# Low parts of the weight tiles in the residual phases: subtracted on VectorE instead of GpSimd

## The chip, the cores and the metric

One NeuronCore of one Trainium2 chip runs the whole kernel. The metric is device time in microseconds (us) of one execution; the kernel before takes a median of 3825.16 us over three runs (3824.62 to 3828.6). The engines are called as the profile calls them: PE is TensorE, DVE is VectorE, ACT is ScalarE, POOL is GpSimd, and SP is SyncE, whose queue (SPq) issues nearly all DMAs here.

## What is computed

A trunk of four residual layers over a sequence of 2048 tokens with 1024 features. Each layer normalises its input with a scale and a shift that come from the conditioning vector `c`, sends it through a token mixer, and adds the result back through a gate. A final norm ends it.

```python
cond = jax.nn.silu(c)
for layer in range(DEPTH):                      # 4 layers
    mod = cond @ ada_w[layer] + ada_b[layer]    # 1024 x 3072
    shift, scale, gate = jnp.split(mod[:, None, :], 3, axis=-1)
    h = rms_norm(x, norm_w[layer]) * (1.0 + scale) + shift
    ...                                         # y = mixer(h) @ w_out: recurrence, delta rule, pooling, attention
    x = x + gate * y
return rms_norm(x, final_norm_w)
```

## The kernel before

The tokens are taken in two halves of 1024, and each half passes through all layers before the next starts. Within a half, features lie on the 128 partitions (8 blocks of 128, `KT`) and tokens along the free side, in two chunks of 512 (`NCH`). All big products are computed in float32 accuracy from rounded parts: an operand is split into a high part (rounded to `fp32r`) and a low part (what the rounding left over), and each product is three matmuls, high x high, low x high and high x low (`Weights.multiply`, L192). One product of a 128-column weight tile with 512 tokens is 8 x 3 = 24 matmuls.

A **weight tile** goes through four engines. SP loads it (`load_to`, L157) into one of two raw buffers, ACT rounds it to its high part (`round_to`, L166) in one of three slots, POOL subtracts the high part from the raw tile, which gives the low part (`subtract_to`, L174), and PE multiplies. Three counters tie them together. `w_rounded` tells the subtraction that the high part is there. `w_split` counts the subtractions: PE waits for it before a product, and SP waits for it before it loads a tile into the raw buffer that the subtraction frees, so the load of tile t waits for the subtraction of tile t - 2. `w_projected` counts products: ACT waits for it before it rounds tile t into the slot of tile t - 3.

A **residual phase** (`residual_phase`) stands behind each mixer, four in each half. It multiplies the mixer's output with the output weights in 16 steps, eight blocks of features for chunk 0 (steps 0 to 7) and then for chunk 1 (steps 8 to 15), one weight tile in each step. In step j, DVE waits for product j, adds it to the residual (L651, called x_res here), adds the squares of step j - 1 to a sum (L634), and in steps 8 to 15 scales one block of chunk 0 for the next layer (L591) and, in every second step, subtracts a low part of it (L599). ACT rounds a weight tile, squares the new residual (L716) and rounds the next layer's input (L610, L613). POOL has the other low parts: of the mixer's output (L622) and of the next layer's input (L599). After step 7 and after step 15 PE sums the squares over the partitions (L540), and ACT makes 1/rms from it (L693, L698). Behind the loop DVE, ACT and POOL normalise chunk 1: this is called the tail here. The first products of the next phase run meanwhile. After the last layer of a half the norm is the final one: DVE alone computes it (L586), and PE and DVE turn and stage the output.

Two of the eight residual phases, those behind layers 0 and 1 of the first half, also compute the **modulation** of a later layer (`Modulation`, `late` in the code): 24 pieces of `ada_w` of 512 KB each are loaded by SP (L218) and multiplied and accumulated by DVE, two in each of the steps 3 to 14 (L231, L234). PE sums what was accumulated after steps 7, 11 and 15 (L242). In SP's queue, step j has the load of weight tile j + 2 first and then two pieces, from step 5 on; those two pieces are the ones that DVE uses in its step j - 2. The queue is in order, so a piece is not issued before the weight load ahead of it has had its `w_split`.

The order on each engine is the order in which the code is written; no scheduler moves anything.

Of the kernel before, what the change touches and what calls it, by code (L numbers as in the profile page):

```python
# [4 lines left out]
F32 = mybir.dt.float32  # L5
# [14 lines left out]
SLOTS = 3  # L20
# [105 lines left out]
class Weights:  # L126
# [4 lines left out]
    def __init__(self, core, sources):  # L131
        self.nc, self.sources = core.nc, sources
        self.raw = [core.sb(f"w_raw{i}", [P, KT, P]) for i in range(2)]
        self.hi = [core.sb(f"w_hi{i}", [P, KT, P], F32R) for i in range(SLOTS)]
        self.lo = [core.sb(f"w_lo{i}", [P, KT, P], F32R) for i in range(SLOTS)]
        self.arrived = [core.kept_sem(f"w_arrived{i}") for i in range(2)]
        self.rounded = core.kept_sem("w_rounded")
        self.split = core.kept_sem("w_split")
        self.projected = core.kept_sem("w_projected")
        self.loads, self.rounds, self.subtracts = 0, 0, 0  # L140
        self.tiles, self.products, self.last = 0, 0, {}

    def begin(self, uses):
# [26 lines left out]
    def subtract_to(self, pool, end):  # L170

        for j in range(self.subtracts, min(end, len(self.sources))):
            pool.wait_ge(self.rounded, j + 1)
            self.nc.gpsimd.tensor_tensor(self.lo[j % SLOTS][:, :, :], self.raw[j % 2][:, :, :],  # L174
                                         self.hi[j % SLOTS][:, :, :].bitcast(F32),
                                         ALU.subtract).then_inc(self.split, 1)
            self.subtracts = j + 1

    def multiply(self, pe, out, j, x_hi, x_lo, cols, waits=(), each_k=None):

# [270 lines left out]
def residual_phase(core, A, half, layer, depth):  # L451
# [14 lines left out]
    with ExitStack() as ctx:  # L466
# [158 lines left out]
        @block.vector  # L625
        def _(dve):
            core.enter(dve)

            def add_square(j):
                c, d = steps[j]  # L630
                dve.wait_ge(s_sq, j + 1)
                if d:
                    dve.wait_ge(s_add, j)
                    nc.vector.tensor_tensor(total[c][:, :], total[c][:, :], sq[j % 2][:, :], ALU.add).then_inc(s_add, 1)  # L634
                else:
                    nc.vector.tensor_copy(total[c][:, :], sq[j % 2][:, :]).then_inc(s_add, 1)

            if not ingest:
                for k in range(0, KT, 2):
                    y_low(dve, nc.vector, 0, k)  # L640
            core.fence(dve, engines)
            for j, (c, d) in enumerate(steps):
                if not ingest and c + 1 < NCH and d % 2 == 0:
                    y_low(dve, nc.vector, c + 1, d)
                dve.wait_ge(*projected(j))
                here = x[:, d, cs[c]]
                if ingest:
                    ins = nc.vector.tensor_copy(here, ring[j % 2][:, :])
                else:
                    col = layer * KT + d  # L650
                    ins = nc.vector.scalar_tensor_tensor(here, ring[j % 2][:, :], core.modG[:, col:col + 1],  # L651
                                                         here, op0=ALU.mult, op1=ALU.add)
                ins.then_inc(s_x, 1)
                if j:
                    add_square(j - 1)
                if c > 0 and not ada:
                    norm_dve(dve, c - 1, d)
                if late and 3 <= j <= 14:
                    late.accumulate(dve, 2 * (j - 3), 2 * (j - 2))
            add_square(len(steps) - 1)  # L660
            if ada:
                ada.accumulate(dve, 0, ada.pieces)
                ada.finish(dve)
                for k in range(KT):
                    norm_dve(dve, 0, k)
            for k in range(KT):
                norm_dve(dve, NCH - 1, k)
            if late:
                late.finish(dve)
            if final:  # L670
                for n in range(2 * (HALF // P)):
                    t, g = n // 2, n % 2
                    dve.wait_ge(s_tout, n + 1)
                    if t >= 2 and g == 0:
                        dve.wait_ge(s_out[t % 2], 16 * (t // 2))
                    nc.vector.tensor_copy(stage[t % 2][:, g * CH:g * CH + CH], core.bank[2 + n % 2][:, :])\
                        .then_inc(s_stage, 1)
            core.leave(dve, "dve")
# [53 lines left out]
        def _(pool):  # L732
# [4 lines left out]
                    y_low(pool, nc.gpsimd, 0, k)  # L737
                w.subtract_to(pool, tile0 + 3)
            for j, (c, d) in enumerate(steps):
                if not ingest and j:  # L740
                    w.subtract_to(pool, min(tile0 + j + 3, after))
                if not ingest and c + 1 < NCH and d % 2:
                    y_low(pool, nc.gpsimd, c + 1, d)
                if c > 0 and not ada:
                    norm_pool(pool, c - 1, d)
            if ada:
                for k in range(KT):
                    norm_pool(pool, 0, k)
            w.subtract_to(pool, after)
            for k in range(KT):  # L750
                norm_pool(pool, NCH - 1, k)
            core.leave(pool, "pool")
# [1886 lines left out]
```

## Time and profile before

| what | before |
|---|---|
| median of three runs | 3825.16 us |
| the profiled execution: its time, and its span in the trace | 3826.64 us, 3824.7 us |
| PE busy | 3390.8 us (89%) |
| DVE busy | 2283.8 us (60%) |
| ACT busy | 1531.1 us (40%) |
| POOL busy | 1119.4 us (29%) |
| mean granted clock of PE | 0.934 of full speed |

The span is the time from the first to the last instruction in the trace; 1.9 us of the execution lie around it. Busy shares are averages over phases that are limited by different things, so a change within the residual phases is read in those phases: by tables of busy time over stretches of the span, by the timeline of one engine, and by what ended its idle time.

### The profile page before, as it was taken

How to read it: one execution, taken by the hardware profiler on the slowest of the kernel's cores; microseconds unless marked ns; L12 is line 12 of the kernel's file. 1: busy time of each engine (PE TensorE's matmuls, PEld its weight loads, DVE VectorE, ACT ScalarE, POOL GpSimd, SP SyncE). 2: the span in 40 equal slices, each digit the busy share in tenths (PEclk: the TensorE clock that was granted, in tenths of full speed). 3: DMA queues.
4: the chain of work that ended last, by engine and by line, in shares of the span. 5: the costliest groups of instructions: out<-in, count | busy, mean ns of one | idle time of the engine just before them, and what ended most of it. 6: DMA issues, size and time to landing. Idle time of an engine off the chain costs nothing.

```text
span 3824.7 us, 49542 instructions
## 1 busy us (share of the span) xinstructions
PE 3390.8 (89%) x19143; PEld 2736.8 (72%) x19143; DVE 2283.8 (60%) x3754; ACT 1531.1 (40%) x2443; POOL 1119.4 (29%) x581
## 2 busy tenths in 40 slices
PE   3798789989887999799977988997998889989997
PEld 2576568778785777688765766786888767777876
DVE  5797656974465554455547765578645554555554
ACT  1665355433343313422336655543333431252232
POOL 0322333311133223322332234332211432342232
PEclk6898889999998999899998999999999999999999
DMA  5233425545664112311141112454548321221112
GB/s 189 79 100 109 168 76 143 130 121 138 214 218 164 46 44 61 70 34 35 50 148 32 50 51 68 121 140 120 135 119 302 97 56 36 69 73 34 34 51 88
DMA packets 563255, 383.84 MB, mean 100 GB/s; under 512 B 67162, under 2 KB 529997, under 8 KB 563021
## 3 DMA queue, kind: packets, MB, share of 16 engines
q1 hardware_dynamic: 563021, 380.68, 33.6%
q8 instruction: 152, 2.49, 0.3%
q14 instruction: 82, 0.67, 0.1%
HBM read 299.01 MB, written 80.54 MB: 99 GB/s over the span
## 4 chain that ended last, share of the span: by engine, by line
PE 73%; DVE 11%; DMA 4%; ACT 4%; issue 4%; POOL 2%; SPq 1%; POOLq 0%; ACTq 0%; DVEq 0%
PE bank L192 56%; DMA res_ada<-in_ada_w 2%; DVE dnp_conv L1642 2%; POOL w_lo L174 1%; PE bank L2119 1%; DVE res_ada_sums L234 1%; PE bank L2323 1%; DVE res_sq_total L634 1%; DVE dnp_diag_term L1720 1%; PE bank L2351 1%; DVE dnp_diag_inv L1723 1%; PE bank L1919 1%; ACT res_h L610 1%; PE bank L1343 1%; PE bank L2365 1%
## 5 line engine op out<-in xcount | busy, mean ns | idle before, releaser
L192 PE MATMUL bank<-h_hi,w_hi 128*128 128x512 f32 x3616 | 1482.4, 410 | 117.2 <-DVE h_lo L622 36.0
L192 PE MATMUL bank<-h_lo,w_hi 128*128 128x512 f32 x3616 | 1433.9, 397 | 0.0
L192 PE MATMUL bank<-h_hi,w_lo 128*128 128x512 f32 x3616 | 1432.4, 396 | 0.0
L174 POOL TENSOR_TENSOR w_lo<-w_raw,w_hi 128x1024 fp32r<-128x1024 f32 x292 | 737.9, 2528 | 1578.2 <-ACT w_hi L166 1578.1
L192 PEld LDWEIGHTS bank<-h_hi,w_hi 128*128 128x128 f32 x3616 | 695.7, 192 | 300.4 <-issue 133.1
L192 PEld LDWEIGHTS bank<-h_lo,w_hi 128*128 128x128 f32 x3616 | 696.3, 193 | 150.8 <-issue 12.7
L192 PEld LDWEIGHTS bank<-h_hi,w_lo 128*128 128x128 f32 x3616 | 694.1, 192 | 151.4
L1642 DVE SCALAR_TENSOR_TENSOR dnp_conv<-dnp_raw,dn_conv_w,dnp_conv 128x512 f32<-128x512 f32 x288 | 248.3, 862 | 172.7 <-ACT dnp_conv L1475 165.3
L166 ACT ACTIVATE w_hi<-w_raw 128x1024 fp32r<-128x1024 f32 x292 | 305.5, 1047 | 52.7 <-DMA w_raw<-in_swa_w_in 26.0
L716 ACT ACTIVATE res_sq<-x_res 128x512 f32<-128x512 f32 x160 | 100.5, 629 | 431.3 <-DVE x_res L651 390.6
L651 DVE SCALAR_TENSOR_TENSOR x_res<-bank,mod_gate,x_res 128x512 f32<-128x512 f32 x128 | 95.9, 749 | 263.5 <-PE bank L192 262.4
L599 POOL TENSOR_TENSOR h_lo<-res_h,h_hi 128x512 fp32r<-128x512 f32 x64 | 95.5, 1493 | 257.4 <-ACT h_hi L613 257.4
L2308 POOL TENSOR_TENSOR swa_probs<-swa_probs,swa_tiny 128x1024 f32<-128x1024 f32 x32 | 60.7, 1898 | 369.2 <-DVE swa_tiny L2522 369.2
L1467 ACT ACTIVATE dnp_raw<-bank 128x512 f32<-128x512 f32 x96 | 56.9, 593 | 262.3 <-PE bank L192 257.2
L610 ACT ACTIVATE res_h<-res_h,mod_shift,mod_scale 128x512 f32<-128x512 f32 x128 | 103.6, 809 | 137.8 <-DVE res_h L591 137.1
L591 DVE TENSOR_TENSOR res_h<-x_res,res_rstd 128x512 f32<-128x512 f32 x128 | 113.9, 912 | 66.5 <-ACT res_rstd L698 66.5
L234 DVE SCALAR_TENSOR_TENSOR res_ada_sums<-res_ada,vectors,res_ada_sums 128x1024 f32<-128x1024 f32 x63 | 101.4, 1609 | 57.1 <-DMA res_ada<-in_ada_w 53.8
L929 DVE SCALAR_TENSOR_TENSOR rg_u<-rg_u_in,rg_params,rg_u 128x512 f32<-128x512 f32 x96 | 133.2, 1388 | 3.4
L2495 DVE TENSOR_TENSOR swa_probs<-bank,swa_rel_bias 128x128 f32<-128x128 f32 x128 | 30.9, 282 | 170.8 <-PE bank L2339 170.8
L622 DVE TENSOR_TENSOR h_lo<-y,h_hi 128x512 fp32r<-128x512 f32 x64 | 108.9, 1737 | 37.4 <-ACT h_hi L688 36.4
L634 DVE TENSOR_TENSOR res_sq_total<-res_sq_total,res_sq 128x512 f32<-128x512 f32 x140 | 123.3, 881 | 0.1
L1491 ACT ACTIVATE y<-dnp_conv 128x512 f32<-128x512 f32 x96 | 60.3, 628 | 150.6 <-DVE dnp_conv L1642 150.5
(303 smaller groups left out, 4545.4 us busy)
## 6 DMA issues: line engine op xcount, KB each, us to landing
dnr_in<-dn_planes SPq DMA_DIRECT2D x112, 512.0 KB, 7.8
dn_planes<-y SPq DMA_DIRECT2D x192, 256.0 KB, 2.8
res_ada<-in_ada_w SPq DMA_DIRECT2D x72, 512.0 KB, 5.1
w_raw<-in_dn_w_in SPq DMA_DIRECT2D x64, 512.0 KB, 4.6
w_raw<-in_swa_w_in SPq DMA_DIRECT2D x36, 512.0 KB, 3.8
w_raw<-in_rg_w_in SPq DMA_DIRECT2D x32, 512.0 KB, 4.2
w_raw<-in_rg_w_out SPq DMA_DIRECT2D x32, 512.0 KB, 4.1
w_raw<-in_dn_w_out SPq DMA_DIRECT2D x32, 512.0 KB, 4.2
```

What stands on the lines that cost most here:

```text
L166: self.nc.scalar.activation(self.hi[j % SLOTS][:, :, :], self.raw[j % 2][:, :, :], ACT.Copy).then_inc(self.rounded, 1)
L174: self.nc.gpsimd.tensor_tensor(self.lo[j % SLOTS][:, :, :], self.raw[j % 2][:, :, :], self.hi[j % SLOTS][:, :, :].bitcast(F32), ALU.subtra ...
L192: ins = self.nc.tensor.matmul(out, w[slot][:, k, :], x[:, k, cols], start=(k == 0 and n == 0), stop=(k == KT - 1 and n == 2))
L234: ins = V.scalar_tensor_tensor(acc[:, :], piece[:, :], cond[:, k:k + 1], acc[:, :], op0=ALU.mult, op1=ALU.add)
L591: nc.vector.tensor_tensor(hf[m % NHF][:, :], x[:, k, cs[c]], rstd[:, :], ALU.mult).then_inc(s_t, 1)
L610: nc.scalar.activation(hf[m % NHF][:, :], hf[m % NHF][:, :], ACT.Identity, scale=core.modA[:, col:col + 1], bias=core.modB[:, col:col + 1] ...
L622: alu.tensor_tensor(h_lo[:, k, cs[c]], y[:, k, cs[c]], h_hi[:, k, cs[c]].bitcast(F32), ALU.subtract)\
L634: nc.vector.tensor_tensor(total[c][:, :], total[c][:, :], sq[j % 2][:, :], ALU.add).then_inc(s_add, 1)
L651: ins = nc.vector.scalar_tensor_tensor(here, ring[j % 2][:, :], core.modG[:, col:col + 1], here, op0=ALU.mult, op1=ALU.add)
L716: nc.scalar.activation(sq[j % 2][:, :], x[:, d, cs[c]], ACT.Square).then_inc(s_sq, 1)
L929: ins = V.scalar_tensor_tensor(u[c][:, :], u_in[c][:, k:k + CH], p[:, k:k + 1], u[c][:, :], op0=ALU.mult, op1=ALU.add)
L1642: ins = V.scalar_tensor_tensor(conv[to][:, :], raw[r][:, k:k + CH], tap(par, k, n), conv[to][:, :], op0=ALU.mult, op1=ALU.add)
```

## The change

In the residual phases the subtraction for the low part of a weight tile moves from POOL to DVE. POOL still does it for the first three tiles of each residual phase (two of them in the phase before) and in all other phases. In step j (1 to 15) DVE subtracts tile j + 2, behind the sum of squares and ahead of the norm and of the modulation's pieces, and behind the loop it subtracts the third tile of the next phase, behind the last sum of squares and ahead of the tail. In the last residual phase of the program there are no tiles beyond its own, so there DVE subtracts tiles 3 to 15 alone. Each of these subtractions waits for `w_rounded` of its tile and for the subtraction before it, whichever engine did that. What POOL subtracts next, in the following phase, waits for DVE's last one.

```diff
--- before.py
+++ after.py
@@ -137,7 +137,7 @@
         self.rounded = core.kept_sem("w_rounded")
         self.split = core.kept_sem("w_split")
         self.projected = core.kept_sem("w_projected")
-        self.loads, self.rounds, self.subtracts = 0, 0, 0
+        self.loads, self.rounds, self.subtracts, self.others = 0, 0, 0, 0
         self.tiles, self.products, self.last = 0, 0, {}
 
     def begin(self, uses):
@@ -171,10 +171,19 @@
 
         for j in range(self.subtracts, min(end, len(self.sources))):
             pool.wait_ge(self.rounded, j + 1)
+            if j == self.others:
+                pool.wait_ge(self.split, j)
             self.nc.gpsimd.tensor_tensor(self.lo[j % SLOTS][:, :, :], self.raw[j % 2][:, :, :],
                                          self.hi[j % SLOTS][:, :, :].bitcast(F32),
                                          ALU.subtract).then_inc(self.split, 1)
             self.subtracts = j + 1
+
+    def subtract_on(self, eng, alu, j):
+
+        eng.wait_ge(self.rounded, j + 1)
+        eng.wait_ge(self.split, j)
+        alu.tensor_tensor(self.lo[j % SLOTS][:, :, :], self.raw[j % 2][:, :, :],
+                          self.hi[j % SLOTS][:, :, :].bitcast(F32), ALU.subtract).then_inc(self.split, 1)
 
     def multiply(self, pe, out, j, x_hi, x_lo, cols, waits=(), each_k=None):
 
@@ -653,6 +662,8 @@
                 ins.then_inc(s_x, 1)
                 if j:
                     add_square(j - 1)
+                if not ingest and j and tile0 + j + 2 < after:
+                    w.subtract_on(dve, nc.vector, tile0 + j + 2)
                 if c > 0 and not ada:
                     norm_dve(dve, c - 1, d)
                 if late and 3 <= j <= 14:
@@ -663,6 +674,8 @@
                 ada.finish(dve)
                 for k in range(KT):
                     norm_dve(dve, 0, k)
+            if not ingest and tile0 + len(steps) + 2 < after:
+                w.subtract_on(dve, nc.vector, tile0 + len(steps) + 2)
             for k in range(KT):
                 norm_dve(dve, NCH - 1, k)
             if late:
@@ -737,8 +750,6 @@
                     y_low(pool, nc.gpsimd, 0, k)
                 w.subtract_to(pool, tile0 + 3)
             for j, (c, d) in enumerate(steps):
-                if not ingest and j:
-                    w.subtract_to(pool, min(tile0 + j + 3, after))
                 if not ingest and c + 1 < NCH and d % 2:
                     y_low(pool, nc.gpsimd, c + 1, d)
                 if c > 0 and not ada:
@@ -746,7 +757,10 @@
             if ada:
                 for k in range(KT):
                     norm_pool(pool, 0, k)
-            w.subtract_to(pool, after)
+            if ingest:
+                w.subtract_to(pool, after)
+            else:
+                w.subtracts = w.others = after
             for k in range(KT):
                 norm_pool(pool, NCH - 1, k)
             core.leave(pool, "pool")
```

On DVE, step 13 of the phase behind layer 0 of the first half (with the modulation: `res_1_ada` are the pieces, `res_1_sq_total` the sum of squares, `res_1_h` the scaled residual), before:

```order
L651 SCALAR_TENSOR_TENSOR x_res<-bank,mod_gate,x_res 128x512
L634 TENSOR_TENSOR res_1_sq_total<-res_1_sq_total,res_1_sq 128x512
L591 TENSOR_TENSOR res_1_h<-x_res,res_1_rstd 128x512
L599 TENSOR_TENSOR h_lo<-res_1_h,h_hi 128x512
L234 SCALAR_TENSOR_TENSOR res_1_ada_sums<-res_1_ada,vectors,res_1_ada_sums 128x1024 x2
```

and after:

```order
L660 SCALAR_TENSOR_TENSOR x_res<-bank,mod_gate,x_res 128x512
L643 TENSOR_TENSOR res_1_sq_total<-res_1_sq_total,res_1_sq 128x512
L185 TENSOR_TENSOR w_lo<-w_raw,w_hi 128x1024
L600 TENSOR_TENSOR res_1_h<-x_res,res_1_rstd 128x512
L608 TENSOR_TENSOR h_lo<-res_1_h,h_hi 128x512
L243 SCALAR_TENSOR_TENSOR res_1_ada_sums<-res_1_ada,vectors,res_1_ada_sums 128x1024 x2
```

The subtraction of the weight tile (L185, out `w_lo`) has come in ahead of the norm and of the two pieces; each step has one. Nothing moves in SP's queue.

On DVE, the last step of the same phase and what follows it, before:

```order
L651 SCALAR_TENSOR_TENSOR x_res<-bank,mod_gate,x_res 128x512
L634 TENSOR_TENSOR res_1_sq_total<-res_1_sq_total,res_1_sq 128x512
L591 TENSOR_TENSOR res_1_h<-x_res,res_1_rstd 128x512
L599 TENSOR_TENSOR h_lo<-res_1_h,h_hi 128x512
L634 TENSOR_TENSOR res_1_sq_total<-res_1_sq_total,res_1_sq 128x512
L591 TENSOR_TENSOR res_1_h<-x_res,res_1_rstd 128x512 x2
```

and after:

```order
L660 SCALAR_TENSOR_TENSOR x_res<-bank,mod_gate,x_res 128x512
L643 TENSOR_TENSOR res_1_sq_total<-res_1_sq_total,res_1_sq 128x512
L185 TENSOR_TENSOR w_lo<-w_raw,w_hi 128x1024
L600 TENSOR_TENSOR res_1_h<-x_res,res_1_rstd 128x512
L608 TENSOR_TENSOR h_lo<-res_1_h,h_hi 128x512
L643 TENSOR_TENSOR res_1_sq_total<-res_1_sq_total,res_1_sq 128x512
L185 TENSOR_TENSOR w_lo<-w_raw,w_hi 128x1024
L600 TENSOR_TENSOR res_1_h<-x_res,res_1_rstd 128x512 x2
```

Two subtractions now stand here: one ahead of the last sum of squares, for which PE waits, and one between it and the norm of chunk 1.

On POOL, the start of that phase, before:

```order
L622 TENSOR_TENSOR h_lo<-y,h_hi 128x512 x4
L174 TENSOR_TENSOR w_lo<-w_raw,w_hi 128x1024 x2
L622 TENSOR_TENSOR h_lo<-y,h_hi 128x512
L174 TENSOR_TENSOR w_lo<-w_raw,w_hi 128x1024 x2
L622 TENSOR_TENSOR h_lo<-y,h_hi 128x512
```

and after, the whole of the phase:

```order
L631 TENSOR_TENSOR h_lo<-y,h_hi 128x512 x4
L176 TENSOR_TENSOR w_lo<-w_raw,w_hi 128x1024
L631 TENSOR_TENSOR h_lo<-y,h_hi 128x512 x4
L608 TENSOR_TENSOR h_lo<-res_1_h,h_hi 128x512 x8
L1256 UNCONDITIONAL_BRANCH
```

Before, the weight tiles stood between POOL's low parts of the mixer's output and of the next layer's input; now these follow one another directly, and the last row is already the next phase.

## Rows read from the trace of the kernel before

**Rows 1.** Page: busy time, share of the span and instructions of each engine

```profile
PE 3390.8 (89%) x19143; PEld 2736.8 (72%) x19143; DVE 2283.8 (60%) x3754; ACT 1531.1 (40%) x2443; POOL 1119.4 (29%) x581
```

**Rows 2.** Steps 3 to 15, two phases: length, busy (instructions), clock, DMA

```profile
1135.50:1244.10 108.60, 81.55 (x323) 65.36 (x321) 64.94 (x61) 34.82 (x46) 37.65 (x17) 0.86 0.51 174
2285.30:2354.30 69.00, 66.72 (x290) 53.93 (x289) 38.43 (x37) 33.80 (x46) 35.48 (x17) 1.00 0.31 88
```

**Rows 3.** Waits of SP's queue, 340 to 490 us: total, times, longest

```profile
SPq L157 <- POOL w_lo L174: 106.8, 14, 21.5
```

**Rows 4.** Timeline of SP's queue, first phase with the modulation

```profile
372.35 0.37 SPq L157 DMA_DIRECT2D w_raw<-in_rg_w_out  x1
...
424.20 0.38 SPq L157 DMA_DIRECT2D w_raw<-in_rg_w_out  x1
...
439.93 0.38 SPq L157 DMA_DIRECT2D w_raw<-in_rg_w_out  x1
```

**Rows 5.** Timeline of DVE in the same phase: start, length, idle before

```profile
377.83 0.75 DVE L231 TENSOR_SCALAR res_ada_sums<-res_ada,vectors 128x1024 f32<-128x1024 f32 x1 [3.55 <-DMA res_ada<-in_ada_w]
...
429.34 2.67 DVE L234 SCALAR_TENSOR_TENSOR res_ada_sums<-res_ada,vectors,res_ada_sums 128x1024 f32<-128x1024 f32 x2 [7.86 <-DMA res_ada<-in_ada_w]
...
437.56 0.74 DVE L651 SCALAR_TENSOR_TENSOR x_res<-bank,mod_gate,x_res 128x512 f32<-128x512 f32 x1
...
445.38 3.02 DVE L234 SCALAR_TENSOR_TENSOR res_ada_sums<-res_ada,vectors,res_ada_sums 128x1024 f32<-128x1024 f32 x2 [4.32 <-DMA res_ada<-in_ada_w]
```

**Rows 6.** Groups of one shape: count, busy us, mean ns, idle before

```profile
L174 POOL TENSOR_TENSOR w_lo<-w_raw,w_hi 128x1024 fp32r<-128x1024 f32 x292 | 737.9, 2528 | 1578.2 <-ACT w_hi L166 1578.1
L166 ACT ACTIVATE w_hi<-w_raw 128x1024 fp32r<-128x1024 f32 x292 | 305.5, 1047 | 52.7 <-DMA w_raw<-in_swa_w_in 26.0 <-DMA w_raw<-in_rg_w_in 10.1 <-DMA w_raw<-in_swa_w_out 9.0
L2512 DVE TENSOR_TENSOR swa_probs<-swa_probs,swa_tiny 128x1024 f32<-128x1024 f32 x32 | 39.0, 1217 | 0.0
```

**Rows 7.** Steps 3 to 15 of the first modulation phase, in six stretches

```profile
372.93:404.35 31.42, 22.02 (x96) 17.57 (x94) 22.44 (x18) 8.40 (x12) 15.58 (x7) 0.90 0.65 220
404.35:431.93 27.58, 23.33 (x90) 18.43 (x90) 7.90 (x10) 8.27 (x10) 4.78 (x2) 0.86 0.35 117
431.93:448.31 16.38, 7.18 (x24) 5.48 (x24) 11.85 (x12) 6.04 (x8) 7.05 (x3) 0.72 0.48 167
448.31:459.74 11.43, 11.29 (x41) 9.70 (x42) 7.30 (x8) 3.02 (x4) 4.07 (x2) 0.65 0.55 175
459.74:475.41 15.67, 15.67 (x71) 12.96 (x70) 10.58 (x12) 6.07 (x8) 6.04 (x3) 1.00 0.58 193
475.41:479.85 4.44, 0.61 (x3) 0.18 (x1) 4.33 (x6) 3.02 (x4) 0.00 (x0) 1.00 0.69 224
```

**Rows 8.** Timeline of PE, phase without modulation, product of step 10

```profile
3365.88 0.47 PE L192 MATMUL bank<-h_hi,w_hi 128*128 128x512 f32 x1 [0.77 <-POOL w_lo L174]
```

**Rows 9.** Timeline of DVE, phase without modulation, step 15 and tail

```profile
3080.59 0.75 DVE L651 SCALAR_TENSOR_TENSOR x_res<-bank,mod_gate,x_res 128x512 f32<-128x512 f32 x1 [1.46 <-PE bank L192]
...
3081.85 2.83 DVE L591 TENSOR_TENSOR res_h<-x_res,res_rstd 128x512 f32<-128x512 f32 x1
...
3090.71 1.29 DVE L591 TENSOR_TENSOR res_h<-x_res,res_rstd 128x512 f32<-128x512 f32 x2 [4.83 <-ACT res_rstd L698]
```

**Rows 10.** Timeline of POOL, the same place

```profile
3081.66 2.47 POOL L174 TENSOR_TENSOR w_lo<-w_raw,w_hi 128x1024 fp32r<-128x1024 f32 x1 [3.69 <-ACT w_hi L166]
```

**Rows 11.** Timeline of PE, same place: squares' sum, pooling phase's third product

```profile
3085.94 2.08 PE L540 MATMUL bank<-res_sq_total,ones 128*128 128x512 f32 x2 [5.39 <-DVE res_sq_total L634]
...
3107.72 0.79 PE L192 MATMUL bank<-h_hi,w_hi 128*128 128x512 f32 x1 [6.75 <-ACT pool_u L2145]
```

**Rows 12.** Timeline of ACT, the same tail: norm of the third block

```profile
3096.57 0.82 ACT L610 ACTIVATE res_h<-res_h,mod_shift,mod_scale 128x512 f32<-128x512 f32 x1 [2.20 <-DVE res_h L591]
```

**Rows 13.** Timeline of DVE, the final norm of the first half

```profile
1981.54 7.47 DVE L586 SCALAR_TENSOR_TENSOR x_res<-x_res,vectors,res_rstd 128x512 f32<-128x512 f32 x8 [3.92 <-ACT res_rstd L698]
```

**Rows 14.** Loads of weight tiles, all phases

```profile
DMA to landing us min/median/max: 3.6/4.2/7.7
```

## The prediction

> **What bounds the kernel now.** I read the page first, and in it the share of PE [rows 1]: PE is the engine that most of the kernel waits on, so a change on DVE and POOL counts only where PE is idle. Then I cut the residual phases out and compared the same twelve steps, from x_res of step 3 to x_res of step 15, in a phase with the modulation and in one without [rows 2]. They take 108.6 us in the one and 69.0 us in the other. The reader is to see that in the 69.0 us PE is busy for 66.7 at a granted clock of 1.00, the higher of its two levels (2.4 GHz): six of the eight residual phases run at PE's pace, 5.75 us for a step on average, and DVE (38.4 busy) has room. In the 108.6 us PE is busy for 81.6 at a mean granted clock of 0.86, between its two levels, and neither DVE (64.9) nor the DMA (half busy) is full. So there it is a chain of waits.
>
> The chain is found in the waits of SP's queue and the timelines. In that stretch SP's load of a weight tile stood waiting for the subtraction 14 times, 106.8 us in all [rows 3], and the two pieces of the modulation stand behind that load in the queue. DVE waits for the pieces: with the load issued at 439.93, the first piece is used at 445.38, after 4.32 us of idle DVE, 5.45 us behind the issue [rows 4, 5]. For the issues at 372.35 and 424.20 it is 5.48 and 5.14 us. The next x_res stands behind the pieces in DVE's order. So in the two modulation phases: subtraction, weight load, pieces, DVE, next step.
>
> **Part 1: the subtraction itself.** 125 are moved (16 in seven residual phases, 13 in the last). On POOL one takes 2528 ns [rows 6]. The nearest row on DVE is a subtraction of the same 128x1024 size, 1217 ns with no idle ahead of it [rows 6]; its second operand is smaller, so the size is only near. I take 1.22 us. From below, the half-sized operations of DVE in a tail start 0.65 us apart (the pair of 1.29) [rows 9]; from above, a DVE operation that meets a POOL subtraction takes 2.83 us, as at 3081.85 beside POOL's at 3081.66 [rows 9, 10]. I take the middle value since POOL's remaining low parts come, by the order, after DVE's subtraction in a step.
>
> **Part 2: the modulation phases.** Where the time is lost is not on DVE but in the issue. Before, the subtraction of tile j + 2 followed ACT's rounding, ahead of x_res of step j where POOL was free: the load at 372.35 is issued 0.58 us ahead of x_res of step 3 (372.93, where the first stretch starts) [rows 4, 7]. Now it stands behind x_res and the sum of squares, which take 1.26 us (3080.59 to 3081.85) [rows 9], and lasts 1.22, so the load goes out 2.5 us behind x_res. Then 5.45 us to the first piece, and the two pieces take 2.6 us up to the next x_res where nothing on POOL disturbs them (2.67 for the pair at 429.34) [rows 5]. A step takes 2.5 + 5.45 + 2.6 = **10.55 us**. The trace has one such step already: from 437.56 the load went out 2.37 us late, since POOL was, and the step took 10.75, up to 448.31 where a stretch ends [rows 4, 5, 7].
>
> Stretch by stretch [rows 7]:
> - Steps 3 to 6, 31.42: four at 10.55, and two low parts of the mixer's output on DVE between pieces and x_res at 0.6 each: 43.4.
> - Steps 7 and 8, 27.58: step 7 ends with PE (it sums the modulation, then multiplies), so it stays. In step 8 the subtraction waits for a rounding that comes only after 1/rms, so DVE's shorter one helps: 1.2 less, 26.4.
> - Steps 9 and 10, 16.38: 21.1. Step 9 lost nothing before, as its pieces were early.
> - Step 11, 11.43: again PE's (busy for 11.29 of it): unchanged.
> - Steps 12 and 13, 15.67: 21.1.
> - Step 14, 4.44: its last piece comes early; it gets the subtraction, 5.7.
>
> The sum is 129.1 against 106.9: +22.2 us, and in the second such phase the same (its additional 1.7 us lie in the steps that PE sets). **Term: +44.4 us.** Queued behind the new wait on DVE are the norm, the pieces and the next x_res; PE waits for x_res two products on, and has that time.
>
> **Part 3: the six other phases.** DVE gets 1.22 us in a step of 5.75 in which it was busy for 38.4 / 12 = 3.2 [rows 2]; PE's pace covers it, and it costs nothing as long as DVE's sum stays under PE's 5.75. It takes time from POOL's operations that made DVE's longer, too. One wait goes: in step 10 PE stood 0.77 us for POOL's subtraction [rows 8], which starts when a late rounding is done; DVE's is 1.3 us shorter. What is late next there is PE itself. Six times 0.77: **-4.6 us.** The load of tile j + 4 goes out about 3 us later than before but is wanted only two steps on: it has from 2.5 us behind x_res to two steps and 1.26 less a rounding of 1.05 [rows 6], that is 8.6 us, and no weight load took more than 7.7 [rows 14].
>
> **Part 4: the tails.** In step 15, PE waits for the last sum of squares, and its matmul starts 5.35 us behind x_res (3085.94 and 3080.59) [rows 9, 11]. In that time a 0.65 us operation took 2.83, because POOL subtracted [rows 9, 10]: 2.2 us that go, against 1.22 that come: 1.0 us sooner. Then the next subtraction waits for a rounding of 1.05 us that ACT starts behind 1/rms, so the norm of chunk 1 starts 1.05 + 1.22 - 1.0 + 0.1 (for two waits) = 1.3 us later than at 3090.71. But ACT's stall of 2.20 us in the middle of that norm [rows 12] came from the same meeting of DVE with POOL's subtraction and goes. I count -0.7 us where the path leads through the end of the tail (delta rule and pooling: PE's 6.75 us for ACT, which enters the phase only then [rows 11], twice each, modulation phases included), with bounds of -1.0 and +1.3, and -1.0 where it leads through PE's sum (attention, twice). Sum: 4 x -0.7 + 2 x -1.0 = **-4.8 us.** In the final norm of the first half nothing stood in the way before the last sum, so 1.2 us come there, and 2.3 (rounding and subtraction) before the eight operations, whose 7.47 us (eight at 0.66 would be 5.3) lose 2.1 [rows 13]: **+1.4 us.** The last phase of the program has no subtraction there.
>
> **Sum.** 44.4 - 4.6 - 4.8 + 1.4 = +36.4 us on the profiled execution, 3826.6 us, which lies 1.5 above the median of the three runs: **3863 us**, 1.0% more.
>
> **The rivals.**
> *The move pays (other side).* If a subtraction on DVE frees the raw buffer sooner than one on POOL, because it takes 1.22 us instead of 2.53 [rows 6], each of the nine steps that the chain sets in a modulation phase loses 1.3 us instead of gaining: 2 x 9 x -1.3 = -23, with the other terms -8, 3795 us. It decides at the place in DVE's order: DVE would have to reach the subtraction when the rounding ends. For it speaks the page "GPSIMD Engine Reference" of the Trainium skill, section 4.1 Engine selection, which wants elementwise work on VectorE and calls GpSimd about twice as slow with two inputs; the trace agrees (2528 ns against 1217, 2.1 times). Against it speaks that DVE is then in the pieces of the step before, waiting for a DMA [rows 5]. Chance 0.03.
> *A draw.* DVE is freed from POOL's subtractions (a pair of pieces took 3.02 against 2.67 [rows 5]) by as much as it takes over, and the issue has slack after all: 3827 us. The page "Perfetto Trace Analysis" of the Trainium skill, section Optimizing Scalar/DVE Operations, says that moving work between these two might not help since they share a read port of SBUF; by that alone the sum would be nought, 3826.6 us. Against the draw: the 10.75 us step above. Chance 0.03.
> *Only the subtraction counts.* The later issue is covered, and each of the 24 modulation steps grows by 1.22: +29 - 8 = +21, 3848 us. For it: before, some loads went out early and waited. Against it: DVE's idle time before the pieces. Chance 0.09.
> *More.* The subtraction meets POOL's low parts and takes 2.5: 18 steps at 1.3, +23, 3886 us; or loads in the six other phases land after 8.6 us, half a us in each of 78 steps, 3902 us. Against it: [rows 14], and the order. Chance 0.10.
>
> **How the numbers follow.** The forecast has the remaining 0.75. Its own spread is the first piece at 5.14 to 5.48 us (18 steps: 6 us), tails to +1.3 instead of -0.7 (8 us), the subtraction from 0.65 on (18 x -0.6 = -10 us): 3850 to 3877. To hold 8 in 10 the range takes in the smaller loss, 3846, and on the other side a part of the larger, 3880. 0.2%, about what a measurement of this kernel tells from no change, is 7.7 us: faster 0.03, same 0.03, slower 0.94.
>
> **What would show it.** In the changed profile: modulation phases of 129 us over those twelve steps, with steps of some 10.5 us and SP's loads waiting for a DVE subtraction 2.5 us behind x_res; subtractions of 1.2 us on DVE; no wait of PE in step 10; PE's wait for the last sum of squares 4.4 instead of 5.39 us; other phases at 69 us or just under. I am wrong if the modulation phases stay near 107 us, or if DVE's subtractions take over 2 us.

## The result, and the profile after

The changed kernel takes 3865.53 us (median of four runs, 3863.25 to 3868.34) against 3824.96 for the kernel before: the ratio is 1.0104, with a 95% interval of 1.0091 to 1.0117. That is +40.6 us, where +36.4 had been worked out; the time lies in the range that was given, 3846 to 3880 us. The profiled execution took 3868.34 us, its span is 3866.4.

Line numbers have moved: x_res is now L660, the sum of squares L643, DVE's subtraction L185, POOL's L176, the norm L600, DVE's work on a piece L240 and L243. The page's busy times, to be laid beside [rows 1]:

```profile
PE 3402.5 (88%) x19143; PEld 2746.7 (71%) x19143; DVE 2288.5 (59%) x3879; ACT 1536.7 (40%) x2443; POOL 802.3 (21%) x456
```

The 125 subtractions, from the groups of one shape (count, busy us, mean ns, idle before), beside [rows 6]:

```profile
L176 POOL TENSOR_TENSOR w_lo<-w_raw,w_hi 128x1024 fp32r<-128x1024 f32 x167 | 425.1, 2546 | 1162.7 <-ACT w_hi L166 1162.7
L185 DVE TENSOR_TENSOR w_lo<-w_raw,w_hi 128x1024 fp32r<-128x1024 f32 x125 | 152.5, 1220 | 84.4 <-ACT w_hi L166 84.4
```

DVE took over 152.5 us and is busy for only 4.7 us more than before. The other 148 us are what its operations had been lengthened by when they met POOL's subtractions. For the sum of squares, before and after:

```profile
L634 DVE TENSOR_TENSOR res_sq_total<-res_sq_total,res_sq 128x512 f32<-128x512 f32 x140 | 123.3, 881 | 0.1
L643 DVE TENSOR_TENSOR res_sq_total<-res_sq_total,res_sq 128x512 f32<-128x512 f32 x140 | 100.6, 718 | 0.1
```

In the trace before, the 31 of these that overlap a subtraction on POOL take 1.57 us on average, and the 106 that overlap nothing of POOL's take 0.68. x_res, which reads one operand from a bank that PE wrote, takes 0.75 us in either case. So DVE's busy time is not where the 40 us went.

Steps 3 to 15 of the second modulation phase and of a phase without modulation (window, length, busy us and count of PE, PEld, DVE, ACT, POOL, then granted clock, DMA share, GB/s), beside [rows 2]:

```profile
1160.42:1290.95 130.53, 86.15 (x322) 68.36 (x320) 65.11 (x73) 34.98 (x46) 6.39 (x5) 0.80 0.43 145
2332.33:2400.22 67.89, 66.40 (x290) 54.00 (x288) 38.12 (x49) 34.73 (x46) 6.45 (x5) 1.00 0.33 92
```

The one is 22.0 us longer than before, with PE, DVE, ACT and POOL all less busy in share; the other is 1.0 us shorter. The first modulation phase in the stretches of [rows 7]:

```profile
371.85:414.94 43.09, 25.46 (x96) 19.80 (x94) 20.54 (x23) 8.45 (x12) 2.55 (x2) 0.83 0.43 148
414.94:442.38 27.44, 23.83 (x90) 19.07 (x90) 10.18 (x12) 8.39 (x10) 0.00 (x0) 0.83 0.34 115
442.38:464.90 22.52, 7.28 (x24) 5.61 (x24) 11.46 (x14) 6.05 (x8) 1.28 (x1) 0.70 0.42 140
464.90:477.25 12.35, 12.21 (x47) 10.54 (x48) 5.64 (x8) 3.03 (x4) 1.29 (x1) 0.71 0.38 129
477.25:498.86 21.61, 17.44 (x66) 13.63 (x64) 11.73 (x15) 6.06 (x8) 1.28 (x1) 0.84 0.53 172
498.86:504.44 5.58, 0.10 (x1) 0.00 (x0) 5.47 (x8) 3.03 (x4) 0.00 (x0) 0.84 0.53 165
```

The chain in one step of that phase: first SP's queue, then DVE (start, length, line, [idle before <- what ended it]), beside [rows 4, 5]:

```profile
396.05 0.38 SPq L157 DMA_DIRECT2D w_raw<-in_rg_w_out  x1
396.47 1.05 SPq L227 DMA_DIRECT2D res_ada<-in_ada_w  x2
407.16 0.38 SPq L157 DMA_DIRECT2D w_raw<-in_rg_w_out  x1
```

```profile
393.55 0.74 DVE L660 SCALAR_TENSOR_TENSOR x_res<-bank,mod_gate,x_res 128x512 f32<-128x512 f32 x1
394.21 0.68 DVE L643 TENSOR_TENSOR res_sq_total<-res_sq_total,res_sq 128x512 f32<-128x512 f32 x1
394.81 1.22 DVE L185 TENSOR_TENSOR w_lo<-w_raw,w_hi 128x1024 fp32r<-128x1024 f32 x1
401.46 2.67 DVE L243 SCALAR_TENSOR_TENSOR res_ada_sums<-res_ada,vectors,res_ada_sums 128x1024 f32<-128x1024 f32 x2 [5.44 <-DMA res_ada<-in_ada_w]
404.05 0.69 DVE L631 TENSOR_TENSOR h_lo<-y,h_hi 128x512 fp32r<-128x512 f32 x1
404.65 0.75 DVE L660 SCALAR_TENSOR_TENSOR x_res<-bank,mod_gate,x_res 128x512 f32<-128x512 f32 x1
```

x_res at 393.55, subtraction from 394.81, weight load issued at 396.05 (2.50 behind x_res), first piece used at 401.46 (5.41 behind the issue), next x_res at 404.65 (3.19 behind that, with a low part of 0.6 in between): 11.1 us, and DVE stands idle for 5.44 of them, for a DMA whose issue waited for DVE itself. SP's wait for that subtraction, from 340 to 515 us (total, times, longest), beside [rows 3]:

```profile
SPq L157 <- DVE w_lo L185: 128.8, 14, 15.4
```

### The profile page after: what moved, and what is told of

The parts are those of the page before. It is cut to its first block, busy times and chain, and to the rows that moved or that the text cites. A ratio compares the mean times of both kernels' runs of the same rounds, so it can differ in the third digit from the quotient of the medians.

```text
span 3866.4 us, 49675 instructions
## 1 busy us (share of the span) xinstructions
PE 3402.5 (88%) x19143; PEld 2746.7 (71%) x19143; DVE 2288.5 (59%) x3879; ACT 1536.7 (40%) x2443; POOL 802.3 (21%) x456
## 4 chain that ended last, share of the span: by engine, by line
PE 73%; DVE 11%; DMA 6%; issue 4%; ACT 3%; POOL 1%; SPq 1%; POOLq 0%; ACTq 0%; DVEq 0%
PE bank L201 56%; DMA res_ada<-in_ada_w 3%; DVE dnp_conv L1656 2%; PE bank L2133 1%; DVE res_sq_total L643 1%; PE bank L2337 1%; DVE dnp_diag_term L1734 1%; DVE res_ada_sums L243 1%; PE bank L1933 1%; PE bank L2365 1%; PE bank L1916 1%; DVE dnp_diag_inv L1737 1%; PE bank L2379 1%; PE bank L1357 1%; PE bank L1924 1%
## 5 line engine op out<-in xcount | busy, mean ns | idle before, releaser
L176 POOL TENSOR_TENSOR w_lo<-w_raw,w_hi 128x1024 fp32r<-128x1024 f32 x167 | 425.1, 2546 | 1162.7 <-ACT w_hi L166 1162.7
L660 DVE SCALAR_TENSOR_TENSOR x_res<-bank,mod_gate,x_res 128x512 f32<-128x512 f32 x128 | 96.0, 750 | 238.9 <-PE bank L201 238.8
L185 DVE TENSOR_TENSOR w_lo<-w_raw,w_hi 128x1024 fp32r<-128x1024 f32 x125 | 152.5, 1220 | 84.4 <-ACT w_hi L166 84.4
L631 POOL TENSOR_TENSOR h_lo<-y,h_hi 128x512 fp32r<-128x512 f32 x64 | 89.1, 1408 | 394.7 <-ACT h_hi L701 394.7
L243 DVE SCALAR_TENSOR_TENSOR res_ada_sums<-res_ada,vectors,res_ada_sums 128x1024 f32<-128x1024 f32 x63 | 80.9, 1284 | 99.3 <-DMA res_ada<-in_ada_w 96.6
L251 PE MATMUL bank<-ones,res_ada_sums 128*128 128x1 f32 x144 | 32.2, 353 | 99.4 <-DVE res_ada_sums L243 99.4
```

Source lines behind the costliest of these rows:

```text
L185: alu.tensor_tensor(self.lo[j % SLOTS][:, :, :], self.raw[j % 2][:, :, :], self.hi[j % SLOTS][:, :, :].bitcast(F32), ALU.subtract).then_in ...
L243: ins = V.scalar_tensor_tensor(acc[:, :], piece[:, :], cond[:, k:k + 1], acc[:, :], op0=ALU.mult, op1=ALU.add)
L631: alu.tensor_tensor(h_lo[:, k, cs[c]], y[:, k, cs[c]], h_hi[:, k, cs[c]].bitcast(F32), ALU.subtract)\
```

## The experiments

Each ratio is to the kernel before as it ran beside that experiment, with a median of 3826.16 or 3827.59 us. Cuts in a diff are marked by `...`.

**Does the loss lie in the modulation phases?** GpSimd keeps the subtraction there, VectorE has it elsewhere.

```diff
+        on_dve = not ingest and not late
...
-                if not ingest and j and tile0 + j + 2 < after:
+                if on_dve and j and tile0 + j + 2 < after:
                     w.subtract_on(dve, nc.vector, tile0 + j + 2)
...
```

> The change everywhere but in the two modulation phases, where GpSimd keeps the subtraction (31 of the 125 go back). Theory (the loss lies in the chain subtraction, weight load, pieces, next step of these two phases, the rest gains a little): steps 3 to 15 of a modulation phase are back at 107 to 109 us, the 47.7 us that both lost go, and the kernel takes about 3818 us, 6 under before; the six other phases keep their 1.0 us each. Rival (a subtraction on VectorE costs something in every phase): 30 of 125 tiles are a quarter, so only a quarter of the 40 us goes and the kernel stays near 3855.

Measured: 3817.27 us, ratio to the kernel before 0.9977 (0.9966 to 0.9988). Steps 3 to 15 of the second modulation phase and of a phase without one:

```profile
1135.43:1241.27 105.84, 80.27 (x322) 64.80 (x320) 62.78 (x61) 34.90 (x46) 37.38 (x17) 0.85 0.53 179
2281.97:2349.84 67.87, 66.39 (x290) 53.98 (x288) 38.15 (x48) 34.81 (x46) 6.45 (x5) 1.00 0.33 93
```

The diff also has the same condition at the tail and POOL's own calls for these two phases. 32 subtractions went back, 16 in each phase (not the 31 of the expectation), and they carry the whole loss; the 93 that are left on DVE gain some 9 us. The rival's 3855 is out.

**Are the pieces late because of the queue?** SyncE issues them ahead of the weight load of a step, so that they no longer stand behind its wait.

```diff
-                w.load_to(sp, tile0 + j + 3)
                 if late and j == 5:
                     core.fence(sp)
                 if late and j >= 5:
                     late.load(sp, 2 * (j - 5), 2 * (j - 4))
+                w.load_to(sp, tile0 + j + 3)
```

> The changed kernel, where in every step of a modulation phase SyncE issues the two pieces of the modulation ahead of the weight load that waits for the subtraction; nothing else moves. Theory (the pieces are late only because they are queued behind that load): DVE no longer waits for pieces, steps 3 to 15 fall from 131 us to PE's pace, ten steps of some 5.8 and two of 11.4, 80 to 90 us, so the kernel takes 3865 - 2 x (41 to 50) = 3765 to 3785 us. Rival (VectorE's own time in the phase, or the time that a piece needs to land, sets the step): the stretch stays over 120 us and the kernel at 3845 to 3866.

Measured: 3773.57 us, ratio 0.9861 (0.9846 to 0.9876), 92 us under the changed kernel and 53 under the kernel before. Steps 3 to 15 of both modulation phases:

```profile
373.49:457.49 84.00, 75.38 (x322) 61.12 (x320) 67.56 (x72) 35.05 (x46) 8.62 (x5) 0.94 0.68 225
1114.16:1201.41 87.25, 77.79 (x322) 63.26 (x320) 68.95 (x73) 35.04 (x46) 7.21 (x5) 0.90 0.63 216
```

And DVE's work on the pieces in the first of them (busy, mean ns | idle before), in the changed kernel and then with the pieces first:

```profile
L243 DVE SCALAR_TENSOR_TENSOR res_ada_sums<-res_ada,vectors,res_ada_sums 128x1024 f32<-128x1024 f32 x21 | 27.0, 1284 | 44.0 <-DMA res_ada<-in_ada_w 43.1
```

```profile
L243 DVE SCALAR_TENSOR_TENSOR res_ada_sums<-res_ada,vectors,res_ada_sums 128x1024 f32<-128x1024 f32 x21 | 30.3, 1443 | 1.9 <-DMA res_ada<-in_ada_w 0.8
```

43 us of idle DVE ahead of these 21 operations become 0.8, with the same subtractions on DVE. That shows the mechanism: subtraction, issue, pieces, in that order in one queue.

**The same swap on the kernel before**, where GpSimd subtracts (the same diff).

> The kernel before (GpSimd subtracts) with SyncE's pieces ahead of the weight load in the modulation phases. Theory (the same chain already held the kernel before, in the steps where GpSimd was late): steps 3 to 15 fall from 107 to 80 to 90 us, the kernel from 3825 to 3770 to 3790, and little is left between it and the changed kernel with the same swap. Rival (the chain is there only with the subtraction on VectorE): 3815 to 3826.

Measured: 3793.81 us (0.9914, 0.9899 to 0.9929), 4 us over the expected span; 89.54 and 88.06 us for steps 3 to 15. So the chain was there before, as [rows 3, 4] had it. The surprise is the order of the two: with the pieces first, the change that had cost 40 us *gains* 20.

**Where those 20 us come from.** Pieces first, GpSimd subtracts in the modulation phases only (the first two diffs together).

> SyncE's pieces ahead of the weight load, GpSimd subtracts in the two modulation phases and VectorE everywhere else. With the pieces first, VectorE's subtraction in the modulation phases seems to have become worth 20 us less what the other phases give (3774 against 3794). If the modulation phases give nothing of that, this takes 3774; if the other phases give the 9 us that they gave with the old order, it takes 3785 and the modulation phases themselves now gain some 11 from VectorE's subtraction.

Measured: 3783.55 us (0.9893, 0.9876 to 0.9909), so about 10 us come from the other phases and 10 from the modulation phases (steps 3 to 15 of both modulation phases take 179.5 us here and 171.2 with DVE's subtraction). The first of those:

```profile
371.93:461.91 89.98, 78.49 (x322) 63.82 (x320) 69.73 (x60) 34.85 (x46) 40.66 (x17) 0.91 0.62 200
```

DVE is busy for 69.73 us with 60 operations here, and for 67.56 with 72 above: twelve subtractions of 1.22 us more, and less time in all; POOL's subtractions, which lengthened them, are gone (40.66 us of POOL here, 8.62 there).

**Is it the place in DVE's order or the time on DVE?** Two runs. In the first, the changed kernel subtracts ahead of x_res.

```diff
+                if late and j and j != 8:
+                    w.subtract_on(dve, nc.vector, tile0 + j + 2)
                 dve.wait_ge(*projected(j))
                 here = x[:, d, cs[c]]
...
-                if not ingest and j and tile0 + j + 2 < after:
+                if not ingest and (not late or j == 8) and j and tile0 + j + 2 < after:
                     w.subtract_on(dve, nc.vector, tile0 + j + 2)
```

> The changed kernel, where in the modulation phases VectorE subtracts tile j + 2 ahead of x_res of step j instead of behind it and the sum of squares (step 8 stays as it is, since its rounding comes only behind 1/rms). VectorE does the same work. Theory (a step is 2.5 from x_res to the issue + 5.45 + 2.6): the issue comes 1.26 us sooner in each of the some 18 steps that the chain sets, 23 us for both phases, about 3843. Rival (only the time of the subtraction counts, 1.22 us in each step, wherever it stands): no change, 3862 to 3868.

Measured: 3835.54 us (1.0021, 1.0011 to 1.003), 30 us less than the changed kernel for the same work in another order, where 23 were expected. Steps 3 to 15 take 115.87 and 118.72 us, 16.7 and 11.8 less than in the changed kernel; the second is near the expected 11.3, and in the first, steps 10 and 11 alone, which are long in the changed kernel, are 5.1 less. A step of it, DVE and then SP's issue:

```profile
389.55 1.22 DVE L185 TENSOR_TENSOR w_lo<-w_raw,w_hi 128x1024 fp32r<-128x1024 f32 x1
390.68 0.74 DVE L662 SCALAR_TENSOR_TENSOR x_res<-bank,mod_gate,x_res 128x512 f32<-128x512 f32 x1
...
396.02 2.67 DVE L243 SCALAR_TENSOR_TENSOR res_ada_sums<-res_ada,vectors,res_ada_sums 128x1024 f32<-128x1024 f32 x2 [4.00 <-DMA res_ada<-in_ada_w]
...
399.21 1.22 DVE L185 TENSOR_TENSOR w_lo<-w_raw,w_hi 128x1024 fp32r<-128x1024 f32 x1
```

```profile
390.80 0.38 SPq L157 DMA_DIRECT2D w_raw<-in_rg_w_out  x1
```

From subtraction to subtraction it is 9.66 us; 1.26 us of x_res and sum of squares now lie beside the landing of the pieces. In the second run the kernel before gets an operation of the same time and no other change.

```diff
...
                 if j:
                     add_square(j - 1)
+                if late and j:
+                    nc.vector.tensor_reduce(extra[:, j:j + 1], y[:, d, :], AX_X, ALU.max)
```

> The kernel before, GpSimd subtracts, and in the two modulation phases VectorE does an additional operation of some 1.2 us in every step (a maximum over 128x1024 of the mixer's output into a column that nobody reads), at the place where the changed kernel subtracts. So VectorE loses the same time, and the issue of the weight load stays as before. Theory (the loss is the later issue): the operation mostly lies in VectorE's wait for the pieces; the kernel stays within 3826 to 3838. Rival (only the time on VectorE counts, 1.22 us x 31): 3855 to 3866.

Measured: 3840.98 us (1.0039, 1.0026 to 1.0052). The time lies far under the rival's 3855, and 3 us over the theory's upper end, 3838. Both modulation phases, and the group of the added operation in the whole kernel:

```profile
369.77:482.95 113.18, 81.13 (x322) 65.43 (x320) 77.96 (x73) 34.83 (x46) 38.59 (x17) 0.83 0.50 167
1138.32:1253.46 115.14, 81.54 (x322) 65.35 (x320) 81.32 (x72) 34.82 (x46) 37.06 (x17) 0.84 0.48 164
L658 DVE TENSOR_REDUCE res_extra<-y 128x1 f32<-128x1024 f32 x30 | 36.3, 1210 | 0.0
```

Of 36.3 us of added work, 6.3 and 6.6 us come out in the phases' length; the rest lies in DVE's waits. So time on DVE does count a little here, about a third, and the larger part of the 47.7 us that the two phases lost is the later issue: with DVE's work kept and only the issue made sooner, the run before this one got 28.5 of them back. How the two would add up within one kernel isn't separated further: here POOL's subtractions still meet DVE's work, in the changed kernel they don't.

**The tails: does an earlier start count?** The profile after showed PE's last sum of squares 1.0 us sooner, as forecast, but the attention phase behind it was 0.4 us longer. The theory was that PE's clock gives the start back. Four tails get a delay.

```diff
...
+            if not ingest and not late and not final:
+                nc.vector.tensor_reduce(extra[:, 0:1], y[:, 0, :], AX_X, ALU.max)
             add_square(len(steps) - 1)
```

> The changed kernel, with an additional VectorE operation of some 1.2 us (a maximum into a column that nobody reads) ahead of the last sum of squares in the four residual phases that are neither modulation phases nor followed by the final norm. PE's wait for that sum grows from 4.4 to 5.6 us there. Theory (the start that the change brought forward by 1.0 us was given back since PE's clock rose as much later): the distance to the next residual phase changes by less than 0.5 us in each, the kernel by 0 to 2 us, 3865 to 3868. Rival (the start counts in full, and the change lost it elsewhere): 1.2 us in each, 5 us, 3870.

Measured: 3876.98 us (1.013, 1.0115 to 1.0145), some 10 us over the changed kernel. The theory that a start is given back in full has fallen. The delay itself came out as 2.2 us and not 1.2, since the last addition now met a low part on POOL (DVE, then PE with its idle before):

```profile
2405.67 1.22 DVE L673 TENSOR_REDUCE res_extra<-y 128x1 f32<-128x1024 f32 x1
2406.80 1.76 DVE L644 TENSOR_TENSOR res_sq_total<-res_sq_total,res_sq 128x512 f32<-128x512 f32 x1
```

```profile
2408.61 1.22 PE L550 MATMUL bank<-res_sq_total,ones 128*128 128x512 f32 x1 [6.58 <-DVE res_sq_total L644]
```

Against the medians of the table in the next section the two attention phases lost 3.6 and 3.5 us, the pooling phase 3.2 and the delta rule 2.7, which varies by itself by as much. PE's work right behind the sum gave a part back: in the second half's attention tail it began 2.2 us later and its last matmul ahead of PE's next idle time started 1.2 us later (42.27 us behind x_res against a median of 41.06); the rest was lost further on. So a start counts, but by an amount that is not the start's; the section on the hardware has what is known of that.

**The tail's subtraction behind the norm.** With the pieces first, the third tile of the next phase is subtracted after the norm of chunk 1 instead of ahead of it.

> The changed kernel with SyncE's pieces first (3774), and the subtraction of the tail (one tile behind the 16 steps of a residual phase) moved behind the norm of chunk 1 on VectorE. In the changed kernel it stands ahead of that norm and of the rounding it waits for, 2.3 us. Theory (the norm is then sooner by its 1.2 to 2.3 us in the six tails that have it and in the final norm of the first half): 3760 to 3768. Rival (the norm is held by ScalarE's rounding anyway, or PE's clock gives it back): 3771 to 3776.

Measured: 3771.03 us (0.9855, 0.984 to 0.987) against 3773.57: the rival's span, and 2.5 us can't be told from nothing with these intervals. The trace has more: the norm does start sooner, 9.12 instead of 11.21 us behind x_res in the tails of both modulation phases, the first half's attention and the delta rule, and ends 2.1 sooner. So ACT's rounding did not hold it. At the next residual phase little of that is left: against the medians of the table in the next section +0.1 and +0.5 us in the attention phases, -0.8 in the delta rule, -0.5 in pooling. Both versions beat the kernel before by 1.4% and the changed one by 2.4%.

## Why the prediction was right

**What bounds it.** That the loss lies in the modulation phases, as a chain through SP's queue, held: moved back there alone, the loss is gone; with the queue's order changed, the wait is gone.

**Part 1.** 1.22 us was taken, 1220 ns measured (1211 to 1228); POOL's low parts did not lengthen it. The lower bound from half-sized operations and the upper one from a meeting both stayed unused.

**Part 2, +44.4.** Measured +25.7 and +22.0, together +47.7. The step was 2.5 + 5.45 + 2.6; the step shown above has 2.50, 5.41 and 2.6 plus the low part. Stretch by stretch, forecast and then measured: 43.4 and 43.09, 26.4 and 27.44, 21.1 and 22.52, 11.4 and 12.35, 21.1 and 21.61, 5.7 and 5.58. The term was too small by 3.3 us, all of it in this phase (the second came out at 22.0 where 22.2 was forecast), and 2.5 of that in its steps 10 and 11, which took 12.14 and 12.35 us. Step 11 was held to be PE's; it is the chain's, too, as the x_res that ends it waited for no product. And in both steps the first piece came late, 7.04 and 7.39 us behind the issue of the weight load where 5.14 to 5.48 had been seen (SP, then DVE):

```profile
455.27 0.38 SPq L157 DMA_DIRECT2D w_raw<-in_rg_w_out  x1
...
467.41 0.38 SPq L157 DMA_DIRECT2D w_raw<-in_rg_w_out  x1
```

```profile
462.31 2.67 DVE L243 SCALAR_TENSOR_TENSOR res_ada_sums<-res_ada,vectors,res_ada_sums 128x1024 f32<-128x1024 f32 x2 [6.47 <-DMA res_ada<-in_ada_w]
...
474.80 0.75 DVE L240 TENSOR_SCALAR res_ada_sums<-res_ada,vectors 128x1024 f32<-128x1024 f32 x1 [6.21 <-DMA res_ada<-in_ada_w]
...
477.25 0.74 DVE L660 SCALAR_TENSOR_TENSOR x_res<-bank,mod_gate,x_res 128x512 f32<-128x512 f32 x1
```

Why these two took longer was not tried; in the second phase the same steps took 10.7 and 11.2 us. The prediction's "18 steps" is nine to a phase, while its own stretches list eight; no term of the sum hangs on that.

**Part 3, -4.6.** Measured -1.0 in each of six phases, -6.2. The wait of 0.77 us in [rows 8] is counted from the modelled end of the matmul before, 0.39 us behind its start, while matmuls follow each other at 0.23; so from start to start the wait cost some 0.9, most of the 1.0. No load came late: the steps are all 5.44 us but the one with the sum of chunk 0.

**Part 4, -4.8 + 1.4.** Within the tails this was near; what is left of it at the next phase was not. PE's wait for the last sum fell to 4.38 us, as forecast (PE, beside [rows 11]):

```profile
2404.56 2.07 PE L549 MATMUL bank<-res_sq_total,ones 128*128 128x512 f32 x2 [4.38 <-DVE res_sq_total L643]
```

ACT's stall of 2.20 us [rows 12] is gone, too; the third block now follows with no idle ahead of it:

```profile
3140.18 0.82 ACT L619 ACTIVATE res_h<-res_h,mod_shift,mod_scale 128x512 f32<-128x512 f32 x1
```

The "-0.7" for the end of the tail was chosen, as its own terms give 1.4 - 2.2 = -0.8. The norm of chunk 1 ended 1.0 us sooner in the second half's delta rule, 1.6 in pooling, 0.5 in the modulation phases. But the distance from x_res of step 15 to the next residual phase, which varies by itself, has to be read over several profiles: the three with the tail's subtraction on POOL (the kernel before and two of the experiments), and the five with it on DVE at the changed kernel's place. Medians and extremes in us:

| phase behind the tail | on POOL | on DVE | forecast | difference of medians |
|---|---|---|---|---|
| attention, first half | 327.79 (327.49 to 327.88) | 328.05 (327.85 to 328.15) | -1.0 | +0.3 |
| attention, second half | 310.25 (310.15 to 313.01) | 310.69 (310.59 to 310.89) | -1.0 | +0.4 |
| delta rule, second half | 640.99 (639.03 to 641.11) | 639.39 (638.57 to 641.47) | -0.7 | -1.6 |
| pooling, second half | 232.98 (232.43 to 233.01) | 230.87 (230.80 to 232.58) | -0.7 | -2.1 |
| final norm and next half's start | 294.22 (294.00 to 296.45) | 295.49 (294.53 to 296.37) | +1.4 | +1.3 |

In every row the two ranges overlap. The tails of the two modulation phases, forecast at -0.7 each, are not in the table; over four profiles with POOL and three with DVE their medians differ by +0.9 and -0.2, with overlap too. All seven together are -1.0 us by the medians and +1.2 in the profiled pair, against -3.4 forecast: that the sum was right isn't shown.

A lead of 1.0 us in the attention rows would show all the same (326.8 and 309.3 us), and it isn't there. So the step that failed is "-1.0 where it leads through PE's sum": the sum is 1.0 us sooner, and the next phase is not. In the second half PE's work behind the sum starts 7.84 to 7.87 us behind x_res in the three profiles and 6.79 to 6.83 in the five, but its last matmul ahead of PE's next idle time starts at 41.08 to 41.16 and at 40.98 to 41.20: the lead is gone there. In the first half it is 41.54 to 41.80 and, in four of the five, 41.39 to 41.51; in the changed kernel's own profile the last matmul starts at 40.00, and that lead went later. In the final norm the eight operations take the time forecast, 7.47 less 2.1, behind a subtraction that waits for its rounding (DVE, beside [rows 13]):

```profile
2029.16 1.23 DVE L185 TENSOR_TENSOR w_lo<-w_raw,w_hi 128x1024 fp32r<-128x1024 f32 x1 [5.78 <-ACT w_hi L166]
2030.30 5.38 DVE L595 SCALAR_TENSOR_TENSOR x_res<-x_res,vectors,res_rstd 128x512 f32<-128x512 f32 x8
```

**The total.** In the profiled pair Part 2 is +47.7, Part 3 -6.2, the tails +1.2, and the stretches ahead of the first residual phase and behind the last -0.8: the 41.7 us between the two spans, but for rounding. Part 2 decides it, and its mechanism held. In the rest a miss of +4.6 in the tails and one of -1.6 in Part 3 partly cancel, which is luck.

**The rivals.** *A draw* had half of it right: DVE got back 148 of the 152.5 us that it took over. But the issue had no slack. *The move pays* named the place in DVE's order as what decides: with the subtraction put ahead of x_res, 30 of the 40 us came back, but the move still didn't pay. With the queue out of the way it does, 20 us, though not by the sooner buffer that this rival had in mind. *Only the subtraction counts* is what the added operation tested: the same time on DVE cost 13 us, a part of the loss and not the whole. *More* needed a subtraction of 2.5 us or late loads, and neither came.

## What to carry to other kernels

When a subtraction, or any step, frees a buffer, ask which queue entry waits for it and what stands behind that entry; a faster engine at a later place in its order can lose, and the price is the full trip through the queue in every step. The cheapest cure may be in the queue: here one line, the weight load moved behind the pieces, was worth more than the choice of the engine and turned its sign. Weigh a move between engines again once such a chain is gone.

## What the runs showed of the hardware

Behind these sums a sooner start did not come out as its own amount, and PE's granted clock is not the same there. Six us of the product behind the last sum of squares of the second half's attention tail, in the kernel before and then in the changed one, where PE had been idle 1.0 us less (columns as above; the third number from the end is the granted clock):

```profile
3406.60:3412.60 6.00, 5.94 (x22) 4.90 (x23) 2.62 (x3) 5.91 (x8) 2.57 (x1) 0.82 0.00 0
```

```profile
3447.70:3453.70 6.00, 5.95 (x18) 4.76 (x19) 2.43 (x3) 4.01 (x5) 0.00 (x0) 0.66 0.00 0
```

0.82 became 0.66: the lower level (1.2 GHz) was kept for longer, and there are 18 matmuls instead of 22. In the pooling tail it went the other way round, 0.75 to 0.80 and 20 to 22:

```profile
3088.40:3094.40 6.00, 5.97 (x20) 4.87 (x21) 2.66 (x3) 5.88 (x8) 2.57 (x1) 0.75 0.01 1
```

```profile
3131.98:3137.98 6.00, 5.97 (x22) 4.88 (x23) 2.43 (x3) 4.02 (x5) 0.00 (x0) 0.80 0.00 1
```

In the first half's attention tail of these two profiles the lead was kept behind the sum and lost some 55 us later, in the product that follows 20 us of idle PE: it took 6.69 us from its first to its last matmul and then 7.97. In its first four us 0.63 became 0.50:

```profile
1624.10:1628.10 4.00, 3.97 (x12) 3.24 (x13) 0.00 (x0) 0.69 (x1) 2.37 (x1) 0.63 0.19 46
```

```profile
1667.90:1671.90 4.00, 4.00 (x10) 3.13 (x11) 0.00 (x0) 0.65 (x1) 2.37 (x1) 0.50 0.16 38
```

That goes with the attention rows of the table, +0.3 and +0.4. The pooling phase's -2.1 isn't the start's alone: its third product waits for ACT, which is in the tail until then, and in four of the five profiles starts 1.6 us sooner, in the fifth 1.1. Behind idle time, the rise to the higher level (2.4 GHz) did not simply move along with PE's start; at 0.43 us a matmul against 0.23, each one that falls on the other side of the rise costs or gives 0.2 us. When the rise comes was not worked out here, and no run set it. So it is shown that the clock differs at these places, and that the start alone doesn't give the size; that nothing else has a part in it is not shown.
